# Turning decode keys and prompt key and value rows by VectorE blocks instead of TensorE transposes

## The chip, the cores and the metric

The kernel runs on one core of a Trainium2 chip. The metric is the device time of one execution in microseconds (us). TensorE does the matrix products and writes to PSUM; VectorE, ScalarE and GpSimd do the elementwise work; SyncE (SP in the profile) issues almost all DMAs of this part of the kernel, in one queue and in program order, and waits on semaphores between them.

## The reference, cut to what matters

One layer of a hybrid attention block is computed for a prompt of 2048 tokens and for 8 decode sequences of 16 new tokens, each with 1024 cached keys:

```
h = rmsnorm(x); proj = h @ w_in           # q, k, v, z, forget gate, merge gates
logits = q . k * HD**-0.5 + bias          # forgetting heads: cumulative log-forget; diff heads: table
p = softmax(masked logits);  out = p @ v
y = x + (sigmoid(ga)*(yf @ w_up_f) + sigmoid(gb)*(yd @ w_up_d)) @ w_o
returns y and the new k, v (and logf) rows of prompt and decode tokens
```

Two parts matter here. The new k and v are outputs with a token per row, while the projection leaves them with a feature per partition and a token per column; they have to be turned. And the cached keys of the decode sequences come from memory with a key per row, while the product q . k sums over the feature, which has to lie on the partitions; they have to be turned too.

## The kernel before, in words

`project` walks over one list, `EVENTS`, which every engine goes through in the same order, doing its own share of each event. The projection has two passes over the tokens (`PASSES`: 1024 columns in 2 chunks of 512, then 1152 columns in 3 chunks of 384). In each pass there are 49 column groups of 128 (`COLUMNS`): a forget-gate group, q k v of feature tiles 0 and 4, eight z, sixteen gate groups, then k v of the other six feature tiles, then their q. A chunk (event `M`) is 24 matmuls (lines 832, 836, 837: high and low parts of weights and activations) into one of two PSUM banks `acc`; event `V` evicts it (line 546 on VectorE for k and v, ScalarE for the others). `LW` loads the weights of a group two groups ahead, `W` splits them on ScalarE (line 579) and VectorE (line 648).

For a k or v group, event `T` turns the evicted columns in the next group's chunks: TensorE transposes 128 by 128 tiles into a PSUM buffer `turn` (line 845), VectorE copies them to `rows` (line 676), and `SR` stores `rows` (lines 385, 388). A feature tile has 8 tiles of tokens in the first pass and 9 in the second, for k and for v.

In the second pass the decode attention is laced in as 16 units, one every 7 chunks ("slots"). Unit n has 4 sequences and 128 features (two heads or two maps of 64). Its events:

- `U`: SP loads the keys of the 4 sequences (line 459), then queries, new keys and biases (lines 467 to 480).
- `K`, two a slot in four slots: TensorE turns 512 keys (four transposes, line 866), VectorE copies them to `kT` (line 750).
- `Q`: scores (line 879), eight products of 32 rows by 512 keys over 128 features and four of 32 by 16. The queries of one head are zero on the other head's features (`q_bd`).
- `E`, `PV`, `G`: exponentials turned, product with the values, merge.

The waits that the change touches are these: TensorE waits for the key load in `K` and for a free `turn` buffer in `turn_slot`; an eviction of group g waits for what reads the same half of `ev` two groups before (lines 523 to 530); SP waits in `U` until the keys of the unit before are turned.

Of the kernel before, what the change touches and what calls it, by code (L numbers as in the profile page):

```python
# [13 lines left out]
ALU = mybir.AluOpType  # L14
# [64 lines left out]
def project(nc, d, keep, link):  # L79
# [18 lines left out]
    with ExitStack() as late:  # L98
# [3 lines left out]
        q_bd, kT_new = late_s.sb("q_bd", [P, SEQS, 2, DEC_SEQ]), late_s.sb("kT_new", [P, SEQS * DEC_SEQ])  # L102
# [13 lines left out]
    with ExitStack() as space:  # L116
# [10 lines left out]
        rows = s.sb("rows", [P, PASS_PROMPT[1], P])  # L127
# [35 lines left out]
    rows_stored, f_summed = s.sem("rows_stored"), s.sem("f_summed")  # L163
    F_LO = 32
    f_act, f_dve, lf_out, lf_stored = s.sem("f_act"), s.sem("f_dve"), s.sem("lf_out"), s.sem("lf_stored")
    past_in, past_turned, line_made, new_in, nckS_stored = (s.sem(n) for n in (
        "past_in", "past_turned", "line_made", "new_in", "nckS_stored"))
    bucket_in, rbw_made, wide_ready, wide_taken, wide_out, band_in, band_masked, band_stored = (s.sem(n) for n in (
        "bucket_in", "rbw_made", "wide_ready", "wide_taken", "wide_out", "band_in", "band_masked", "band_stored"))
    lfT_in, cum_step, nck_stored = s.sem("lfT_in"), s.sem("cum_step"), s.sem("nck_stored")  # L170
    k_in = [s.sem(f"k_in{b}") for b in range(SEQS)]
    small_in, v_in, sel_in, set_made = s.sem("small_in"), s.sem("v_in"), s.sem("sel_in"), s.sem("set_made")
    scored, added, maxed, weighed = (s.sem(n) for n in ("scored", "added", "maxed", "weighed"))
    v_inverted, v_summed, rows_made, merged, o_made, o_stored = (s.sem(n) for n in (
        "v_inverted", "v_summed", "rows_made", "merged", "o_made", "o_stored"))
# [7 lines left out]
    groups = lambda g: [(t0, min(4, tiles_of(pass_of(g)) - t0)) for t0 in range(0, tiles_of(pass_of(g)), 4)]  # L183

    def events():
# [48 lines left out]
        for n in range(UNITS):  # L234
# [5 lines left out]
            for b in range(SEQS):  # L240
                at(*slot(s0 + b), ("K", n, b, 0), ("K", n, b, 1))
# [9 lines left out]
        for g in range(2, NG):  # L251
            for c in range(len(chunks(g))):
# [26 lines left out]
    split_at, rows_at = {}, {}  # L279
    n_stored = [0, 0]  # L280
    stored_at = {}
    for ev_ in EVENTS:
# [5 lines left out]
        elif ev_[0] in ("H", "T", "K", "E") or ev_[:1] + ev_[2:] == ("F", 4):  # L288
# [3 lines left out]
        elif ev_[0] == "S":  # L292
# [4 lines left out]
            elif kind_of(g) in "qk":  # L297
                n = 1 - pass_of(g)
            n_stored[g % 2] += 16 * n
            stored_at[g] = n_stored[g % 2]  # L300
        elif ev_[0] == "SR":
            rows_at[ev_[1]] = sum(2 - pass_of(g) for g in rows_at) * 16 + 16 * (2 - pass_of(ev_[1]))
# [8 lines left out]
    S_SMALL, S_V = 16 * 11, 16 * 5  # L311
# [5 lines left out]
    def cache(name, n, b):  # L317
# [4 lines left out]
        return src[g * SEQS + b].rearrange("(t p) n -> p t n", p=P)[:, :, ft % 4 * P:ft % 4 * P + P]  # L322
# [14 lines left out]

    def sync(sp):
        for ev_ in EVENTS:
            what = ev_[0]  # L340
            if what == "X":
# [8 lines left out]
                elif t == 7:  # L350
                    sp.dma_start(rb[:], d["rel_bias"]).then_inc(bucket_in, 16)
                    sp.dma_start(hot[:], d["buckets"]).then_inc(bucket_in, 16)
                    for b in range(DEC_BATCH):
                        sp.dma_start(past[:, :, b, :], d["cache_fox_logf"][0, b].rearrange("(t p) h -> p t h", p=P)).then_inc(past_in, 16)
# [6 lines left out]
            elif what == "S":  # L361
# [9 lines left out]
                elif kind in "qk":  # L371
# [5 lines left out]
                    sp.dma_start(d[kind + "_lo"][ft, :, prompt_cols(p)], ev_lo[:, 0:n_p].bitcast(F32)).then_inc(split_stored, 16)  # L377
            elif what == "SR":
# [1865 lines left out]
```

## Time and profile before

| what | us |
|---|---|
| three runs, lowest, median, highest | 2682.9, 2684.1, 2690.7 |
| the profiled execution, span | 2681.3 |
| TensorE busy / weight loads | 2560.4 (95%) / 2055.5 (77%) |
| VectorE busy | 1396.2 (52%) |
| ScalarE busy | 939.4 (35%) |
| GpSimd busy | 392.6 (15%) |
| DMA, share of 16 engines (queue of SP) | 45.8% |

Of the profiled execution the page gives the span, from the first to the last instruction; the median of the runs stands 2.8 us above it. The first pass lasts from about 30 to 600 us, the second to about 1400 us, with the sixteen units between 604 and 1260 us; after that come the prompt's attention and the merge. A busy TensorE is not one that could not be faster: matmuls overlap, so the time from the start of one to the start of the next is what one costs.

### The profile page before, as it was taken

What the parts mean: (1) busy time and instruction counts of PE and PEld (TensorE: products, weight loads), DVE (VectorE), ACT (ScalarE), POOL (GpSimd) and SP (SyncE); (2) the same over time, 40 slices, a digit from 0 to 9 for tenths busy, and PEclk for the clock granted to TensorE, in tenths of its full rate; (3) what the DMA queues carried; (4) which work ended last, traced back from release to release, by engine and by line L of the source; (5) the groups of instructions that cost most, each with busy time, mean ns of one, the idle gap of its engine ahead of it and who ended that gap; (6) DMA issues with size and microseconds to landing.
All of it is one profiled execution on the core that took longest, in us unless ns stands there. A gap on an engine that the chain in (4) does not pass through costs nothing.

```text
span 2681.3 us, 35769 instructions
## 1 busy us (share of the span) xinstructions
PE 2560.4 (95%) x13969; PEld 2055.5 (77%) x13969; DVE 1396.2 (52%) x2235; ACT 939.4 (35%) x1837; POOL 392.6 (15%) x398
## 2 busy tenths in 40 slices
PE   7999999999999999999999899899989989999998
PEld 5788888888999999999985565565556556888897
DVE  5311124314443333344247788788878876655553
ACT  4123321112222222100115654664664666422221
POOL 1100001131100000011244203212311340100000
PEclk9999999999999999999989999999999999999999
DMA  4543334548876677674934045054152422544432
GB/s 134 163 128 110 110 100 135 146 136 220 224 202 183 181 189 198 174 205 135 244 114 92 23 109 126 5 123 104 31 120 49 90 67 83 183 141 133 134 123 93
DMA packets 401352, 352.52 MB, mean 131 GB/s; under 512 B 45121, under 2 KB 364553, under 8 KB 395001
## 3 DMA queue, kind: packets, MB, share of 16 engines
q1 hardware_dynamic: 392048, 331.61, 45.8%
q0 software_dynamic: 9136, 18.63, 2.1%
q8 instruction: 111, 1.82, 0.3%
q14 instruction: 57, 0.46, 0.1%
HBM read 249.71 MB, written 100.19 MB: 130 GB/s over the span
## 4 chain that ended last, share of the span: by engine, by line
PE 81%; DVE 7%; ACT 5%; issue 3%; DMA 2%; SPq 1%; POOL 1%; DVEq 0%; ACTq 0%; POOLq 0%
PE p_acc L832 14%; PE p_acc L837 14%; PE p_acc L836 14%; PE a_op L2074 5%; PE a_sb L2049 4%; PE a_sb L2050 3%; PE a_op L2071 3%; PE a_sa L2027 2%; PE a_sa L2030 2%; PE e_U L1391 2%; PE p_turn L866 2%; PE e_U L1392 2%; PE e_U L1393 2%; ACT a_e L1887 2%; PE a_sa L2028 2%
## 5 line engine op out<-in xcount | busy, mean ns | idle before, releaser
L832 PE MATMUL p_acc<-p_h_hi,p_w_hi 128*128 128x384 f32 (+1 forms) x1960 | 718.1, 366 | 1.4 <-DVE p_h_lo L662 1.4
L837 PE MATMUL p_acc<-p_h_hi,p_w_lo 128*128 128x384 f32 (+1 forms) x1920 | 687.1, 358 | 0.0
L836 PE MATMUL p_acc<-p_h_lo,p_w_hi 128*128 128x384 f32 (+1 forms) x1920 | 686.4, 358 | 0.0
L1918 DVE TENSOR_REDUCE a_nmax<-a_sa 128x1 f32<-128x1024 f32 (+7 forms) x384 | 347.0, 910 | 130.1 <-PE a_sa L2032 43.9
L1887 ACT ACTIVATE a_e<-a_sb 128x512 f32<-128x512 f32 (+3 forms) x640 | 310.6, 533 | 281.7 <-PE a_sb L2050 185.2
L832 PEld LDWEIGHTS p_acc<-p_h_hi,p_w_hi 128*128 128x128 f32 x1960 | 369.7, 189 | 35.8 <-issue 4.0
L837 PEld LDWEIGHTS p_acc<-p_h_hi,p_w_lo 128*128 128x128 f32 x1920 | 361.0, 188 | 30.5
L836 PEld LDWEIGHTS p_acc<-p_h_lo,p_w_hi 128*128 128x128 f32 x1920 | 361.8, 188 | 28.7
L2049 PE MATMUL a_sb<-a_q,a_k 128*128 128x512 f32 (+2 forms) x640 | 277.0, 436 | 21.1 <-ACT a_e L1887 18.1
L648 DVE TENSOR_TENSOR p_w_lo<-p_raw,p_w_hi 128x1024 fp32r<-128x1024 f32 x96 | 129.2, 1346 | 228.6 <-ACT p_w_hi L579 228.5
L2050 PE MATMUL a_sb<-a_q,a_k 68*128 68x512 f32 (+2 forms) x640 | 237.5, 374 | 0.0
L559 POOL TENSOR_SCALAR p_ev_hi<-p_ev 128x896 fp32r<-128x896 f32 (+1 forms) x32 | 33.7, 1052 | 1234.7 <-DVE p_ev L546 1003.9
L2049 PEld LDWEIGHTS a_sb<-a_q,a_k 128*128 128x128 f32 x640 | 124.3, 194 | 109.3 <-ACT a_e L1887 52.1
L579 ACT CAST p_w_hi<-p_raw 128x1024 fp32r<-128x1024 f32 x98 | 102.4, 1045 | 300.0 <-PE p_acc L837 241.6
L1854 ACT ACTIVATE a_sa<-a_sa,a_nmax 128x1024 f32<-128x1024 f32 (+4 forms) x192 | 162.3, 846 | 50.8 <-DVE a_nmax L1918 49.6
L2027 PE MATMUL a_sa<-a_k,a_q 128*128 128x512 f32 (+4 forms) x320 | 132.0, 414 | 41.0 <-ACT a_sa L1854 40.9
L546 DVE COPY p_ev<-p_acc 128x384 f32<-128x384 f32 (+1 forms) x80 | 48.8, 610 | 226.5 <-PE p_acc L837 226.5
L2071 PE MATMUL a_op<-a_w,a_v 128*128 128x512 f32 (+3 forms) x320 | 148.0, 544 | 1.3 <-ACT a_o_raw L1846 0.8
L539 ACT ACTIVATE p_ev<-p_acc 128x384 f32<-128x384 f32 (+1 forms) x80 | 42.7, 534 | 298.5 <-PE p_acc L837 298.1
L2074 PE MATMUL a_op<-a_e,a_v 128*64 128x512 f32 (+3 forms) x640 | 144.5, 565 | 2.9 <-issue 2.9
L2050 PEld LDWEIGHTS a_sb<-a_q,a_k 68*128 68x128 f32 x640 | 124.7, 195 | 23.2 <-issue 10.1
L1990 DVE TENSOR_TENSOR a_run<-a_run,a_e 128x1024 f32<-128x1024 f32 (+3 forms) x128 | 137.1, 1071 | 0.6
(230 smaller groups left out, 3707.4 us busy)
## 6 DMA issues: line engine op xcount, KB each, us to landing
p_raw<-in_w_in SPq DMA_DIRECT2D x98, 512.0 KB, 5.4
s_k_raw<-in_cache_fox_k SPq DMA_DIRECT2D x32, 512.0 KB, 7.1
s_v_raw<-in_cache_fox_v SPq DMA_DIRECT2D x32, 512.0 KB, 6.3
s_k_raw<-in_cache_diff_k SPq DMA_DIRECT2D x32, 512.0 KB, 7.0
s_v_raw<-in_cache_diff_v SPq DMA_DIRECT2D x32, 512.0 KB, 6.4
a_q<-scratch_q_hi SPq DMA_DIRECT2D x32, 512.0 KB, 13.3
a_k<-scratch_k_hi SPq DMA_DIRECT2D x32, 512.0 KB, 15.2
e_pair<-scratch_gT SPq DMA_DIRECT2D x80, 192.0 KB, 2.7
```

The source lines that it names most:

```text
L832: nc.tensor.matmul(acc[a % 2][:, 0:n], hi, h_hi[p][:, k, at:at + n], start=(k == 0), stop=False)
L836: nc.tensor.matmul(acc[a % 2][:, 0:n], hi, h_lo[p][:, k, at:at + n], start=False, stop=False)
L837: last = nc.tensor.matmul(acc[a % 2][:, 0:n], lo, h_hi[p][:, k, at:at + n], start=False, stop=(k == DK - 1))
L1854: nc.scalar.activation(scores_of(ev[1]), scores_of(ev[1]), ACT.Exp, bias=nmax[:, b % 2, c, col:col + 1], accum_out=total[:, b % 2, c, col: ...
L1887: nc.scalar.activation(e[:, u % E_SLOTS, m, cols], sb_[m][:, cols], ACT.Exp).then_inc(e_made, 1)
L1918: nc.vector.tensor_reduce(nmax[:, b % 2, c, col:col + 1], scores_of(ev[1]), axes, ALU.max, negate=True).then_inc(a_maxed, 1)
L1990: nc.vector.tensor_tensor(sum_, sum_, now, ALU.add).then_inc(e_added, 1)
L2027: nc.tensor.matmul(out, q1[z][m][:, qs], k1[z][m][:, k0:k0 + wide], start=True, stop=False)
L2049: nc.tensor.matmul(out, k1[z][m][:, ks], q1[z][m][:, qs], start=True, stop=False)
L2050: nc.tensor.matmul(out, k2[z][m][0:ROW_C + 2, ks], q2[z][m][0:ROW_C + 2, qs], start=False, stop=True).then_inc(b_scored, 1)
L2071: last = nc.tensor.matmul(op[:, cols], v[z][:, kt, :], w[:, u % W_SLOTS, cols], start=(kt == 0), stop=final)
L2074: last = nc.tensor.matmul(op[m * HD:(m + 1) * HD, cols], v[z][:, kt, m * HD:(m + 1) * HD], e[:, u % E_SLOTS, m, cols], start=(kt == 0), st ...
```

## The change

The key load of a unit becomes sixteen DMAs of 32 partitions: half h of the keys (512) and head or map m go to partitions 64h + 32m. VectorE's `transpose` turns every 32 by 32 block by itself, straight from `k_raw` to `kT`, so 64 features lie as two pieces j of 32 and the scores are summed over j in PSUM; the queries are laid out to match (`q_bd`, eight loads) and the new keys too (`kT_new`, two loads). For k and v groups the eviction itself turns the blocks: v straight from `acc` to `ev`, k to `rows` beside the copy to `ev`. The stores then go by four quadrants of 32 partitions each, in runs of 32 elements. Events `T` are gone, `SR` follows the k group itself, and v is stored by `S`.

```diff
-        k_raw = r_.sb("k_raw", [P, SEQS, KT, P])
+        k_raw = r_.sb("k_raw", [P, SEQS, 2 * KT, 2, 32])
-        kT = r_.sb("kT", [P, SEQS, PAST])
+        kT = r_.sb("kT", [P, SEQS, 2, PAST // 2])
...
-                if kind_of(g - 1) in "kv" and pass_of(g) == pass_of(g - 1):
-                    grp = groups(g - 1)
-                    if c < len(grp):
-                        out.append(("T", g - 1, c))
-                        if c + 1 == len(grp):
-                            out.append(("SR", g - 1))
+            if kind_of(g) == "k":
+                out.append(("SR", g))
...
+    def keys_of(n, b, h, m):
+
+        half = cache("k", n, b)[h * 512:(h + 1) * 512, m * HD:(m + 1) * HD]
+        return half.rearrange("(t p) (j c) -> p t j c", p=32, c=32)
+    def store_rows(sp, g, made, done):
...
+        for i in range(4):
+            part, col = slice(32 * i, 32 * i + 32), ft % 4 * P + 32 * i
+            sp.dma_start(d[name + "_p"][prompt_cols(p), col:col + 32].rearrange("(t r) c -> r t c", r=32),
+                         made[part, 0:n_p].rearrange("r (t c) -> r t c", c=32)).then_inc(done, 16)
+            if p == 0:
+                sp.dma_start(d[name + "_s"][:, col:col + 32].rearrange("(t r) c -> r t c", r=32),
+                             made[part, n_p:n_p + P].rearrange("r (t c) -> r t c", c=32)).then_inc(done, 16)
...
-                else:
-                    sp.wait_ge(turned, turn_at["K", n - 1, SEQS - 1, 1] + 1)
                 for b in range(SEQS):
-                    sp.dma_start(k_raw[:, b], cache("k", n, b)).then_inc(k_in[b], 16)
+                    if n:
+                        sp.wait_ge(k_turned, 2 * (SEQS * (n - 1) + b + 1))
+                    for h in range(2):
+                        for m in range(2):
+                            at = 64 * h + 32 * m
+                            sp.dma_start(k_raw[at:at + 32, b], keys_of(n, b, h, m)).then_inc(k_in[b], 16)
...
+        elif kind == "v":
+            last = nc.vector.transpose(dst, src)
         else:
+            if c == 0 and rows_before[g]:
+                eng.wait_ge(rows_stored, rows_before[g])
+            nc.vector.transpose(rows[:, at:at + n], src).then_inc(rows_made, 1)
             last = nc.vector.tensor_copy(dst, src)
...
+                _, n, b = ev_
+                dve.wait_ge(k_in[b], S_K * (n + 1))
+                if n:
+                    dve.wait_ge(scored, n)
+                for j in range(2):
+                    nc.vector.transpose(kT[:, b, j, :].rearrange("p (t r) -> p t r", r=32), k_raw[:, b, :, j, :]).then_inc(k_turned, 1)
...
+                for j in range(2):
+                    for h in range(2):
+                        half = slice(64 * h, 64 * h + 64)
+                        for b in range(SEQS):
+                            q = q_bd[half, j, b].rearrange("p m t -> p (m t)")
+                            nc.tensor.matmul(tab[b * 32:b * 32 + 32, h * 512:h * 512 + 512], q, kT[half, b, j, :],
+                                             start=(j == 0), stop=(j == 1))
```

On TensorE, a slot of the second pass with keys before; the eight transposes stand between two chunks of the projection (`p_acc`):

```order
L836 MATMUL p_acc<-p_h_lo,p_w_hi 128x384
L837 MATMUL p_acc<-p_h_hi,p_w_lo 128x384
L866 MATMUL p_turn<-p_ident,s_k_raw 128x128 x8
L832 MATMUL p_acc<-p_h_hi,p_w_hi 128x384
L836 MATMUL p_acc<-p_h_lo,p_w_hi 128x384
```

In the changed program no row of TensorE reads `s_k_raw`, and none `p_ev`. What is left of the unit's front part is the scores, here between two chunks in the changed program:

```order
L853 MATMUL p_acc<-p_h_hi,p_w_lo 128x384
L879 MATMUL p_tab<-s_kT,s_q_bd 32x512 x16
L884 MATMUL p_tab<-s_kT_new,s_q_bd 32x16 x8
L848 MATMUL p_acc<-p_h_hi,p_w_hi 128x384
L852 MATMUL p_acc<-p_h_lo,p_w_hi 128x384
```

Before, this row read `32x512 x8` and the next `32x16 x4`, with twice the features in each. On SP, the loads of one unit of the gate groups before (`s_k_raw` keys, `s_q_bd` queries, `s_add` biases, `p_raw` projection weights):

```order
L459 DMA s_k_raw<-in_cache_fox_k 128x8x128 x4
L467 DMA s_q_bd<-scratch_qT 64x4x16 x2
L469 DMA s_kT_new<-scratch_kT 128x64
L480 DMA s_add<-scratch_nckS 16x1040 x8
L368 DMA scratch_gT<-p_ev 128x1152
L360 DMA p_raw<-in_w_in 128x8x128
```

and the same unit in the changed program:

```order
L474 DMA s_k_raw<-in_cache_fox_k 32x16x64 x16
L487 DMA s_q_bd<-scratch_qT 32x4x16 x4
L489 DMA s_kT_new<-scratch_kT 32x2x64
L487 DMA s_q_bd<-scratch_qT 32x4x16 x4
L489 DMA s_kT_new<-scratch_kT 32x2x64
L500 DMA s_add<-scratch_nckS 16x1040 x8
L384 DMA scratch_gT<-p_ev 128x1152
L376 DMA p_raw<-in_w_in 128x8x128
```

Fifteen issues became 34 in front of the store and of the next weights. On VectorE, v then k groups of the first pass before (`p_w_lo` is the split of weights):

```order
L546 COPY p_ev<-p_acc 128x512
L676 COPY p_rows<-p_turn 128x512
L546 COPY p_ev<-p_acc 128x512
L676 COPY p_rows<-p_turn 128x512
L648 TENSOR_TENSOR p_w_lo<-p_raw,p_w_hi 128x1024
```

and a k group followed by a v group in the changed program:

```order
L568 STREAM_TRANSPOSE p_rows<-p_acc 128x512
L569 COPY p_ev<-p_acc 128x512
L568 STREAM_TRANSPOSE p_rows<-p_acc 128x512
L569 COPY p_ev<-p_acc 128x512
L671 TENSOR_TENSOR p_w_lo<-p_raw,p_w_hi 128x1024
L564 STREAM_TRANSPOSE p_ev<-p_acc 128x512
```

A k group keeps four instructions for its two chunks, a v group goes from four to two.

## Rows read from the trace of the kernel before

**Rows 1.** Stretches (first pass; one unit; last units): length, busy us, clock, DMA share

```profile
443.00:467.00 24.00, 24.00 (x118) 19.88 (x116) 10.83 (x14) 4.13 (x7) 3.07 (x2) 1.00 0.45 129
872.00:911.00 39.00, 38.76 (x313) 36.16 (x312) 12.46 (x20) 9.36 (x15) 0.00 (x0) 1.00 0.72 190
1196.00:1233.00 37.00, 36.64 (x306) 34.19 (x304) 16.58 (x30) 2.11 (x2) 5.88 (x4) 1.00 0.57 157
```

**Rows 2.** Groups by line and shape: busy us, mean ns, idle before and its releasers

```profile
L866 PE MATMUL p_turn<-p_ident,s_k_raw 128*128 128x128 f32 x512 | 71.2, 278 | 9.6 <-DVE s_kT L750 4.0 <-DVE s_eT L770 3.5 <-DVE p_rows L676 1.6
L845 PE MATMUL p_turn<-p_ident,p_ev 128*128 128x128 f32 x272 | 42.6, 272 | 0.0
...
L879 PE MATMUL p_tab<-s_kT,s_q_bd 128*32 128x512 f32 x256 | 30.8, 598 | 0.0
L750 DVE COPY s_kT<-p_turn 128x512 f32<-128x512 f32 x128 | 82.7, 684 | 46.6 <-PE p_turn L866 44.9
L546 DVE COPY p_ev<-p_acc 128x512 f32<-128x512 f32 x32 | 22.1, 691 | 109.8 <-PE p_acc L837 109.8
```

**Rows 3.** Order of time, TensorE, a key slot: start us, us, line, what

```profile
910.32 1.03 PE L866 MATMUL p_turn<-p_ident,s_k_raw 128*128 128x128 f32 x8
911.11 0.42 PE L832 MATMUL p_acc<-p_h_hi,p_w_hi 128*128 128x384 f32 x1
...
911.72 0.34 PE L832 MATMUL p_acc<-p_h_hi,p_w_hi 128*128 128x384 f32 x1
...
912.24 0.34 PE L832 MATMUL p_acc<-p_h_hi,p_w_hi 128*128 128x384 f32 x1
```

**Rows 4.** Order of time, TensorE, a turn of the first pass

```profile
109.22 0.60 PE L845 MATMUL p_turn<-p_ident,p_ev 128*128 128x128 f32 x4
109.57 0.48 PE L832 MATMUL p_acc<-p_h_hi,p_w_hi 128*128 128x512 f32 x1
110.35 0.40 PE L832 MATMUL p_acc<-p_h_hi,p_w_hi 128*128 128x512 f32 x1
111.04 0.40 PE L832 MATMUL p_acc<-p_h_hi,p_w_hi 128*128 128x512 f32 x1
```

**Rows 5.** Order of time, TensorE, the scores of one unit

```profile
915.45 1.92 PE L879 MATMUL p_tab<-s_kT,s_q_bd 128*32 128x512 f32 x16
...
917.35 0.44 PE L832 MATMUL p_acc<-p_h_hi,p_w_hi 128*128 128x384 f32 x1
```

**Rows 6.** DMA in 24:30, 93.5:94.2 and 1180:1196 us: packets, MB, share

```profile
q1 hardware_dynamic: 8051, 0.34, 84.1%
...
q1 hardware_dynamic: 873, 0.03, 61.1%
...
q1 hardware_dynamic: 8437, 4.07, 97.1%
```

**Rows 7.** Order of time, SP's issues: small loads; one unit; and its weights

```profile
21.83 5.74 SPq L354 DMA_DIRECT2D t_past<-in_cache_fox_logf  x8
...
872.53 3.66 SPq L459 DMA_DIRECT2D s_k_raw<-in_cache_fox_k  x4
881.33 1.25 SPq L467 DMA_DIRECT2D s_q_bd<-scratch_qT  x2
883.26 3.67 SPq L480 DMA_DIRECT2D s_add<-scratch_nckS  x8
...
887.43 0.43 SPq L360 DMA_DIRECT2D p_raw<-in_w_in  x1
...
895.17 1.23 DVE L648 TENSOR_TENSOR p_w_lo<-p_raw,p_w_hi 128x1024 fp32r<-128x1024 f32 x1 [0.87 <-ACT p_w_hi L579]
```

**Rows 8.** Order of time, the first unit: loads, weights, the wait of TensorE

```profile
604.20 7.09 SPq L459 DMA_DIRECT2D s_k_raw<-in_cache_fox_k  x4
...
619.32 0.42 SPq L360 DMA_DIRECT2D p_raw<-in_w_in  x1
...
623.68 1.05 ACT L579 CAST p_w_hi<-p_raw 128x1024 fp32r<-128x1024 f32 x1 [6.41 <-DMA p_raw<-in_w_in]
...
631.30 1.11 PE L866 MATMUL p_turn<-p_ident,s_k_raw 128*128 128x128 f32 x4 [4.05 <-DVE s_kT L750]
```

More of the change, by code:

```diff
@@ L126, in project @@
         ev_hi, ev_lo = s.sb("ev_hi", [P, PASS_COLS[1]], F32R), s.sb("ev_lo", [P, PASS_COLS[1]], F32R)
-        rows = s.sb("rows", [P, PASS_PROMPT[1], P])
+        rows = s.sb("rows", [P, PASS_COLS[1]])
         stat = s.sb("stat", [P, 4, TILES])
@@ L182, in project @@
     evictor = lambda g: "act" if kind_of(g) in "qzg" else "dve"
-    groups = lambda g: [(t0, min(4, tiles_of(pass_of(g)) - t0)) for t0 in range(0, tiles_of(pass_of(g)), 4)]
     def events():
@@ L301, in project @@
         elif ev_[0] == "SR":
-            rows_at[ev_[1]] = sum(2 - pass_of(g) for g in rows_at) * 16 + 16 * (2 - pass_of(ev_[1]))
+            rows_at[ev_[1]] = 64 * (sum(2 - pass_of(g) for g in rows_at) + 2 - pass_of(ev_[1]))
     acc_user = {n: g for g, n in acc_at.items()}
@@ L528, in evict @@
                 eng.wait_ge(split_lo_made, split_at[g - 2])
-            if before in "kv":
-                eng.wait_ge(turned, turn_at["T", g - 2, len(groups(g - 2)) - 1] + 1)
         eng.wait_ge(summed, acc_at[g, c] + 1)
@@ L668, in vector @@
                 evict(dve, *ev_[1:])
-            elif what == "T":
-                g, grp = ev_[1:]
-                n = turn_at[ev_]
-                t0, n_t = groups(g)[grp]
-                if grp == 0 and rows_before[g]:
-                    dve.wait_ge(rows_stored, rows_before[g])
-                dve.wait_ge(turned, n + 1)
-                nc.vector.tensor_copy(rows[:, t0:t0 + n_t, :], turn[n % 3][:, 0:n_t * P]
-                                      .rearrange("p (t n) -> p t n", n=P)).then_inc(turn_taken, 1)
             elif what == "F":
@@ L838, in tensor @@
                 last.then_inc(summed, 1)
-            elif what == "T":
-                g, grp = ev_[1:]
-                pe.wait_ge(taken["dve"], taken_at[last_chunk(g)])
-                out = turn_slot(ev_)
-                t0, n_t = groups(g)[grp]
-                for t in range(n_t):
-                    last = nc.tensor.transpose(out[:, t * P:(t + 1) * P], ev[:, g % 2, (t0 + t) * P:(t0 + t + 1) * P], ident[:])
-                last.then_inc(turned, 1)
             elif what == "F" and ev_[2] == 4:
@@ L859, in tensor @@
                 link["attention"]["tensor"](pe, [ev_[1]])
-            elif what == "K":
-                _, n, b, half = ev_
-                if half == 0:
-                    pe.wait_ge(k_in[b], 16 * (n + 1))
-                out = turn_slot(ev_)
-                for t in range(4):
-                    last = nc.tensor.transpose(out[:, t * P:(t + 1) * P], k_raw[:, b, half * 4 + t, :], ident[:])
-                last.then_inc(turned, 1)
             elif what == "Q":
@@ L870, in tensor @@
                 pe.wait_ge(small_in, S_SMALL * (n + 1))
-                pe.wait_ge(turn_taken, turn_at["K", n, SEQS - 1, 1] + 1)
+                pe.wait_ge(k_turned, 2 * SEQS * (n + 1))
                 if n:
                     pe.wait_ge(weighed, n)
-                for c in range(3):
+                for j in range(2):
+                    for h in range(2):
+                        half = slice(64 * h, 64 * h + 64)
[3 more added lines that the diff above has]
+                                             start=(j == 0), stop=(j == 1))
+                for j in range(2):
                     for b in range(SEQS):
-                        q = q_bd[:, b].rearrange("p m t -> p (m t)")
-                        keys = kT[:, b, c * 512:(c + 1) * 512] if c < 2 else kT_new[:, b * DEC_SEQ:(b + 1) * DEC_SEQ]
-                        w = 512 if c < 2 else DEC_SEQ
-                        last = nc.tensor.matmul(tab[b * 32:b * 32 + 32, c * 512:c * 512 + w], q, keys, start=True, stop=True)
+                        q = q_bd[0:HD, j, b].rearrange("p m t -> p (m t)")
+                        last = nc.tensor.matmul(tab[b * 32:b * 32 + 32, PAST:KEYS], q, kT_new[:, j, b * DEC_SEQ:(b + 1) * DEC_SEQ],
+                                                start=(j == 0), stop=(j == 1))
                 last.then_inc(scored, 1)
```

91 lines of the change are left out of this document (46 added, 45 removed).

## The prediction

> **What bounds the kernel now.** I read the busy share of the stretches first, then the groups of TensorE by line and shape, then TensorE in order of time where it does what the change takes away, and last the DMAs and SP's issues.
>
> In a stretch of the first pass TensorE is busy for 24.00 of 24 us, in a unit of the second for 38.76 of 39, among the last units for 36.64 of 37, each at a granted clock of 1.00, the level of 2.4 GHz [rows 1]. VectorE is busy there for 10.83, 12.46 and 16.58 us, the DMAs for 0.45, 0.72 and 0.57. So TensorE sets the pace of both passes, and what leaves its queue there should leave the time, provided that the work that takes its place fits on VectorE (a third busy in a unit) and on the DMAs (nearly three quarters: the tight one).
>
> **Term A: the key transposes go.** The mean of 278 ns [rows 2] isn't their price, since they overlap. In order of time eight of them start at 910.32 and the next product at 911.11: 0.79 us; the first three products behind take 0.61 (911.11 to 911.72) where the next three take 0.52 [rows 3], so the overlap costs 0.09 more. That is 0.88 for eight, 0.11 each, and 512 of them (two instructions a tile) make 56.3 us. Of the 9.6 us in which TensorE idled in front of them [rows 2], 4.05 are one wait in the first unit [rows 8], told under term D; the rest, 5.6, goes. A = -61.9 us.
>
> **Term B: the events T go.** Four stand at 109.22, the next product at 109.57: 0.35; the first three products behind take 0.78 against 0.69 for the next three [rows 4]. With the 0.09 that is 0.44 for four, 0.11 each as before; 272 of them: B = -29.9 us. They had no idle time [rows 2].
>
> **Term C: the scores.** Sixteen wide instructions, and the narrow ones, take from 915.45 to 917.35, 1.90 us [rows 5], though the mean of a wide one is 598 ns [rows 2]: four sequences, in four column blocks of 32, run beside each other. The change makes 32 of them, each with half the rows. Instructions of rows 0-63 and of rows 64-127 could also run side by side, and the 32 then take what 16 took, but for some 0.2 us of more narrow ones: 16 units, +3.2 us. If row halves don't overlap, a unit pays nearly another 1.75 us, +28 in all. No row shows matmuls in different rows overlapping, so these are the bounds. Less than nothing isn't to be had, since the count of columns per row isn't smaller. I take +3.2: four instructions that share no part of the array do overlap here, and two more that share none are the nearest case. The Trainium skill, TensorE: Matmul & The Clock Gate, Rules for kernel authors, says that small tiles in distinct row and column groups run at once; by that it is the lower bound, and rows 5 agree for the columns; for the rows no row here shows it.
>
> **VectorE.** A unit has eight transposes of 128x512 in place of eight copies of 684 ns [rows 2]. No such transpose stands in the trace of before. Reading SBUF instead of PSUM it might take 0.55 us, and with twice the passes 1.37, so -1 to +5.5 us a unit. A unit has 39 us and VectorE 12.46 of work in it: hidden either way. A v group loses two instructions of 0.69, a k group keeps its count, but both now stand between a full bank and its release: some 0.5 us later for 384 columns (0.69 x 384/512). The bank is needed again after the other bank's chunk, 24 matmuls of 0.17 us, 4.2 us: hidden. I count nothing; the cover goes only if VectorE is late by 3 us there.
>
> **DMAs.** Keys go in runs of 256 bytes where they had 512, rows in 128 where they had 512. Priced per packet from three stretches [rows 6]: 24 to 30 us, 8051 packets of 42 bytes, 0.841 x 6 x 16 / 8051 = 10.0 ns; 1180 to 1196, 8437 of 482, 0.971 x 16 x 16 / 8437 = 29.5 ns; and short writes, 873 of 34 bytes, 7.8 ns. A line through the first two gives 13.8 ns for 128 bytes, 19.5 for 256, 30.8 for 512. The keys of a unit are then 8192 x 19.5 / 16 = 10.0 us of all DMA engines instead of 4096 x 30.8 / 16 = 7.9. A unit has 0.72 x 39 = 28.1 us of DMA [rows 1]; it becomes 30.2 in 39 - 3.9 = 35.1, a share of 0.86. A group's rows in the first pass: 4096 x 13.8 / 16 = 3.5 us instead of 1024 x 30.8 / 16 = 2.0. All of this lies beside TensorE: nothing. If a short packet cost as much as a long one (29.5 ns, the upper end) the cover would be gone: a rival below. A rule speaks against the change: the Trainium skill, DMA: Bandwidth & Descriptors, Specifications, wants 512 bytes for the line rate and says that below it the engine reads, modifies and writes. The rows show short packets cheaper each, 10.0 ns against 29.5, though dearer per byte, so they agree with the half of it on the rate; by the rule's other half the time would be that of the third rival's lower price.
>
> **SP.** In a unit it issued 15 loads: keys 3.66 us, queries 1.25 for two, biases 3.67 for eight; now 34, of which 16 are keys and eight queries at 0.62 each, 5.0 us [rows 7] (small loads elsewhere: 8 in 5.74 us, 0.72 each). The keys, limited by the DMAs, hold SP for about 10. Everything behind waits in that queue: the store of a group and the next weights. Weights issued at 887.43 were split by 895.17 + 1.23 = 896.4 [rows 7] and used by the group that starts at 911.11 [rows 3]: 14.7 us of slack, against some 8 us (4.4 more behind the keys for queries and new keys, the rest for the keys themselves) of delay. Hidden for that group; stores, which free `ev`, have less, which is the second rival.
>
> **Term D: the first unit.** Here nothing was loaded ahead. SP's block went from 604.20 to 619.32, where the weights are issued [rows 8]; now it takes 10.0 + 5.0 + 1.2 (two `kT_new`) + 3.7 = 19.9, so they go at 624.1. The cast at 623.68 had waited for them [rows 8], 4.3 us after the issue; it then starts at 628.4, ends at 629.5, with the split (1.23) and two evictions of 0.5 before it all is done at about 632, when TensorE before went on too (631.30 + 1.11 = 632.4). So this unit gains nothing of A: 4 slots of 0.88, 3.5 us back. Its scores also wait for keys that land 2 to 3 us later and are turned behind that: about 3 us (bounds 0 and 8: all of the longer SP block and a transpose train that nothing hides, 5.5). D = +6.5 us.
>
> **Sum.** -61.9 - 29.9 + 3.2 + 6.5 = -82.1 us on the span of 2681.3: 2599.2. The median of the runs is 2.8 us above the span: 2602. About 0.3%, 8 us, can be told from no change by a measurement.
>
> **The rivals.**
>
> 1. Row halves of the scores don't overlap: +28 instead of +3.2 less what narrow ones share, about +27, 2629. For it: no row shows the overlap, and both halves write banks of one PSUM area; against it: the column blocks do overlap [rows 5].
>
> 2. SP's queue is late: a store of the gate groups, behind 34 issues instead of 15, lands 8 us later, an eviction waits for its half of `ev`, and TensorE for the bank. For it: issues of 0.6 to 0.7 us [rows 7] in one queue. Against it: the slack of 14.7 us of the weights. Where a unit's loads fall into a group's last chunk the store has only one chunk, 4.2 us, less to spare; a loss of 2 to 3 us in 12 to 16 units is 33: 2635.
>
> 3. Slower: the packets below 512 bytes are dear, and the DMAs bound the second pass. A unit's DMA time is 28.1 - 7.55 (4096 key packets at 29.5) + 0.512 x c (8192 packets over 16 engines at c ns) against 35.1 us; the break-even is c = 28.4. At c = 29.5, no cheaper than a long one, 16 units lose half a us, and the three last stretches with their rows (21 us before, of a pair of 9216 packets and a unit, 21 - 5.1 - 7.55 + 1.1 x c = 41 against 34) some 7 each: with stalls before the keys about +33, 2635. At 59, twice a long packet's price, a unit takes 20.5 + 30.2 = 50.7 instead of 35.1, 15.6 x 16 = 250, the last stretches about 40 more each, 120, and pairs of the first pass, 0.45 x 24 = 10.8, - 3.8 + 30.2 = 37.2 against 23 for six pairs, 85; less what spreads to neighbours about +420, 3020. It decides for slower than before from about 34 ns: a unit is then 2.9 us over (46 in all) and a last stretch 12 (36), together the 82 that the forecast gains. For it: no 256 byte run stands by itself in a stretch. Against it: 10.0 and 7.8 ns for short packets of both directions [rows 6].
>
> **How the numbers follow.** The forecast has 0.62; row halves 0.16, 2629; SP 0.12, 2635; dear packets 0.06, nearly all of it beyond the break-even; 0.04 for what I don't see. The forecast's own range is 2590 to 2620: terms A and B within 5% (5 us), D from 0 to +12, a gain of up to 5 where VectorE's idle v groups free banks earlier. To hold 8 in 10 the range has to take in the first rival and most of the second: 2588 to 2650. Slower than before is the dear packets and a little of the rest, 0.07; within 0.3% 0.03; faster 0.90.
>
> **What would show it.** On TensorE no transposes of `s_k_raw` and `p_ev`, and products back to back where they stood (A, B). The scores: from their first instruction to the next product 1.9 to 2.1 us (C), or 3.7 (rival 1). The mean of a transpose on VectorE near 0.7 us; over 1.4 would be outside its bounds. A DMA share in unit stretches near 0.86; at 0.97 and more, with TensorE idle in front of products whose weights are late, rival 3. TensorE idle behind evictions that wait for stores, once a unit: rival 2. In the first unit a wait of about 3 us more before the scores (D). The projection should end some 80 us earlier; what follows should not change. I am wrong if TensorE's idle time in the second pass grows by more than 15 us, or if its busy time falls by less than 80.

## The result, and the profile after

The changed kernel takes 2668.95 us (median of four runs, 2663.64 to 2670.56) against 2684.34: a ratio of 0.993, interval 0.992 to 0.995. It is faster by 15 us where 82 were forecast, and the time lies above the range. The profiled execution has a span of 2667.5 us, 13.8 less than before.

The busy shares of three stretches as in [rows 1], and of two longer ones in which the time was lost (columns as there: after the length TensorE, its weight loads, VectorE, ScalarE, GpSimd, the granted clock, the DMA share, GB/s), first of the changed kernel:

```profile
443.00:467.00 24.00, 24.00 (x109) 19.91 (x108) 8.48 (x12) 4.03 (x6) 3.89 (x2) 1.00 0.62 156
872.00:911.00 39.00, 38.58 (x323) 36.24 (x322) 14.60 (x22) 12.03 (x17) 0.00 (x0) 1.00 0.93 220
1196.00:1233.00 37.00, 31.61 (x270) 29.66 (x271) 15.05 (x26) 4.26 (x5) 3.83 (x2) 0.88 0.82 187
600.00:800.00 200.00, 164.62 (x1323) 152.51 (x1325) 78.35 (x120) 36.38 (x50) 17.24 (x8) 0.91 0.89 202
1120.00:1240.00 120.00, 102.30 (x829) 96.18 (x828) 43.35 (x77) 10.89 (x13) 13.82 (x7) 0.91 0.83 170
```

and of the kernel before, the last two:

```profile
600.00:800.00 200.00, 193.42 (x1485) 181.13 (x1487) 89.06 (x137) 41.98 (x56) 17.11 (x8) 0.99 0.80 215
1120.00:1240.00 120.00, 118.92 (x964) 111.85 (x963) 56.39 (x94) 10.90 (x13) 17.02 (x8) 1.00 0.70 194
```

In the first pass TensorE is as full as it was, and in the units that lie beside gate groups (872 to 911) too. Among the first and the last units, most of which meet groups of k, v and q, it now stands idle for 35 of 200 us and 18 of 120, and its clock fell: 0.91 in the mean. The DMA share rose there (0.80 to 0.89, 0.70 to 0.83), but the bytes per second fell (215 to 202, 194 to 170). The prediction's last sign of being wrong is met: TensorE's idle time grew by 28.8 us in the first of these stretches and by 16.6 in the second.

The new work, grouped by shape, and the scores of one unit in order of time, answer to [rows 2] and [rows 5]:

```profile
L766 DVE STREAM_TRANSPOSE s_kT<-s_k_raw 128x512 f32<-128x512 f32 x128 | 81.7, 680 | 6.0 <-DMA s_k_raw<-in_cache_fox_k 5.9
L564 DVE STREAM_TRANSPOSE p_ev<-p_acc 128x512 f32<-128x512 f32 x16 | 11.5, 716 | 53.5 <-PE p_acc L853 53.5
```

```profile
904.17 1.95 PE L879 MATMUL p_tab<-s_kT,s_q_bd 64*32 64x512 f32 x32
905.91 0.29 PE L884 MATMUL p_tab<-s_kT_new,s_q_bd 64*32 64x16 f32 x16
906.13 0.44 PE L848 MATMUL p_acc<-p_h_hi,p_w_hi 128*128 128x384 f32 x1
```

A transpose on VectorE takes what the copy took, 680 ns against 684; the 32 products of half the rows take 906.13 - 904.17 = 1.96 us where 16 took 1.90.

Now one of the waits, followed backwards. On TensorE, VectorE, ScalarE and SP in order of time, with the idle time before an instruction and its releaser in brackets:

```profile
663.63 0.48 PE L919 MATMUL p_tab<-s_sel,s_o_rows 128*64 128x64 f32 x4 [9.72 <-DVE s_o_rows L798]
664.04 0.69 PE L848 MATMUL p_acc<-p_h_hi,p_w_hi 128*128 128x384 f32 x1
```

```profile
659.20 1.22 DVE L671 TENSOR_TENSOR p_w_lo<-p_raw,p_w_hi 128x1024 fp32r<-128x1024 f32 x1 [13.87 <-ACT p_w_hi L602]
...
663.17 0.41 DVE L798 TENSOR_SCALAR s_o_rows<-p_tab,s_stat,s_coef 128x128 f32<-128x128 f32 x1
```

```profile
658.12 1.04 ACT L602 CAST p_w_hi<-p_raw 128x1024 fp32r<-128x1024 f32 x1 [21.10 <-DMA p_raw<-in_w_in]
```

```profile
620.61 0.89 SPq L376 DMA_DIRECT2D p_raw<-in_w_in  x1
621.55 15.80 SPq L474 DMA_DIRECT2D s_k_raw<-in_cache_fox_k  x16
637.45 1.86 SPq L487 DMA_DIRECT2D s_q_bd<-scratch_qT  x4
639.35 0.43 SPq L489 DMA_DIRECT2D s_kT_new<-scratch_kT  x1
639.82 1.86 SPq L487 DMA_DIRECT2D s_q_bd<-scratch_qT  x4
641.72 0.43 SPq L489 DMA_DIRECT2D s_kT_new<-scratch_kT  x1
642.20 3.66 SPq L500 DMA_DIRECT2D s_add<-scratch_nckS  x8
645.90 4.13 SPq L348 DMA_DIRECT2D out_fox_k_p<-p_rows  x4
650.12 0.67 SPq L392 DMA_DIRECT2D scratch_k_hi<-p_ev_hi  x1
650.84 0.44 SPq L393 DMA_DIRECT2D scratch_k_lo<-p_ev_lo  x1
651.32 1.07 SPq L376 DMA_DIRECT2D p_raw<-in_w_in  x1
```

TensorE is idle for 9.72 us because VectorE sits 13.87 us in front of the split of the weights (L671), with all that stands behind it; the split waits for the cast, the cast 21.10 us for the weights, and these were issued at 651.32, 30.7 us after the weights before them. A group lasts some 14 us. In between SP never rests: keys 15.80, small loads 8.4, rows 4.13. There are six such waits in the units, of 5.5 to 10.7 us; in each VectorE sits in front of the split of weights that came late, for 10.9 to 14.6 us. A seventh loss, of 7 us, is another one: the attention waits for its first load. And the price of the idle time is more than itself: the first products behind it take 0.69 and 0.52 us, not 0.34, at a granted clock of 0.50, the lower level, after TensorE had been idle:

```profile
664.00:667.00 3.00, 3.00 (x12) 2.96 (x10) 3.00 (x7) 0.00 (x0) 0.00 (x0) 0.50 0.64 172
```

What the DMA engines did meanwhile: the stretch of the key issues, and that of the 18 small loads, in the unit above and in the next but one:

```profile
622.00:637.00 15.00, 14.04 (x110) 12.71 (x110) 10.16 (x21) 4.88 (x7) 3.84 (x2) 0.91 1.09 234
638.00:646.00 8.00, 8.00 (x51) 7.94 (x50) 3.71 (x7) 0.00 (x0) 0.00 (x0) 1.00 0.49 96
682.00:693.00 11.00, 11.00 (x68) 10.90 (x67) 5.91 (x11) 1.05 (x1) 4.91 (x2) 1.00 1.15 186
694.00:702.00 8.00, 8.00 (x109) 7.30 (x107) 2.30 (x6) 0.00 (x0) 0.00 (x0) 1.00 0.39 69
```

While keys are issued the engines are full (1.09 and 1.15) and SP is held; while SP then issues small loads one by one they are half empty (0.49 and 0.39). In one queue the two times add up. (A share over 1 means that the recorded times of packets overlap.)

### The profile page after: what moved, and what is told of

It reads as the page before. It is cut to its first block, busy times and chain, and to the rows that moved or that the text cites. A ratio compares the mean times of both kernels' runs of the same rounds, so it can differ in the third digit from the quotient of the medians.

```text
span 2667.5 us, 35257 instructions
## 1 busy us (share of the span) xinstructions
PE 2492.8 (93%) x13569; PEld 1988.1 (75%) x13569; DVE 1364.1 (51%) x2195; ACT 938.5 (35%) x1837; POOL 392.5 (15%) x398
## 3 DMA queue, kind: packets, MB, share of 16 engines
q1 hardware_dynamic: 577392, 332.17, 50.8%
q0 software_dynamic: 9136, 18.63, 2.1%
## 4 chain that ended last, share of the span: by engine, by line
PE 66%; SPq 13%; DVE 6%; ACT 5%; issue 4%; DMA 4%; POOL 1%; DVEq 0%; ACTq 0%; POOLq 0%
PE p_acc L848 10%; PE p_acc L853 10%; PE p_acc L852 10%; PE a_op L2080 5%; SPq L474 5%; PE a_sb L2055 4%; PE a_sb L2056 3%; PE a_op L2077 3%; PE a_sa L2033 2%; PE a_sa L2036 2%; PE e_U L1397 2%; PE e_U L1398 2%; PE e_U L1399 2%; SPq L348 2%; ACT a_e L1893 2%
## 5 line engine op out<-in xcount | busy, mean ns | idle before, releaser
L671 DVE TENSOR_TENSOR p_w_lo<-p_raw,p_w_hi 128x1024 fp32r<-128x1024 f32 x96 | 122.1, 1271 | 393.9 <-ACT p_w_hi L602 393.5
L582 POOL TENSOR_SCALAR p_ev_hi<-p_ev 128x896 fp32r<-128x896 f32 (+1 forms) x32 | 39.1, 1221 | 1216.1 <-DVE p_ev L569 974.2
L2056 PEld LDWEIGHTS a_sb<-a_q,a_k 68*128 68x128 f32 x640 | 125.2, 196 | 23.2 <-issue 10.1
L2033 PEld LDWEIGHTS a_sa<-a_k,a_q 128*128 128x128 f32 x320 | 61.7, 193 | 99.0 <-ACT a_sa L1860 77.8
L1397 PE MATMUL e_U<-e_y_hi,e_up_hi 128*128 128x384 f32 (+1 forms) x384 | 128.5, 335 | 4.6 <-DVE e_t L1333 2.4
```

The source lines that it names most:

```text
L1397: nc.tensor.matmul(out, hi, y_hi[:, ft, 0:width(c)], start=(k == 0), stop=False)
L2033: nc.tensor.matmul(out, q1[z][m][:, qs], k1[z][m][:, k0:k0 + wide], start=True, stop=False)
L2056: nc.tensor.matmul(out, k2[z][m][0:ROW_C + 2, ks], q2[z][m][0:ROW_C + 2, qs], start=False, stop=True).then_inc(b_scored, 1)
```

## The experiments

Two theories. Theory 1: SP, which issues in order, has too many DMAs between one load of weights and the next. Theory 2: the short packets need too much time of the DMA engines. Each kernel ran beside the kernel before, three rounds. The third to fifth columns say how far ahead of the kernel before TensorE was at the last product of the first pass, of the unit stretch (third chunk of group 39, at 1263 us before) and of the projection, from the starts of these products in the two traces. A trace is of one execution; that of f3 took 2621.8 us, 13 more than its median, so f3's three columns are low.

| kernel | us | ratio (interval) | first pass | units | projection |
|---|---|---|---|---|---|
| the change | 2669.0 | 0.993 (0.992, 0.995) | 14.2 | 25.4 | 18.5 |
| e1 keys only | 2661.9 | 0.992 (0.990, 0.995) | 0.6 | 22.5 | 22.5 |
| e2 rows only | 2670.3 | 0.994 (0.992, 0.996) | 12.3 | 22.7 | 15.3 |
| e3 keys, few issues | 2654.0 | 0.989 (0.986, 0.991) | 13.2 | 38.5 | 30.8 |
| e4 keys, long runs | 2643.4 | 0.985 (0.982, 0.987) | 12.8 | 50.9 | 43.5 |
| f3 keys and queries as before | 2608.6 | 0.971 (0.970, 0.973) | 12.1 | 79.0 | 70.2 |
| f5 rows, few issues, long runs | 2647.0 | 0.986 (0.984, 0.987) | 13.6 | 42.8 | 38.1 |
| f4 rows, long runs | 2648.1 | 0.986 (0.984, 0.987) | 12.5 | 34.1 | 31.2 |
| f1 weights early | 2646.1 | 0.986 (0.984, 0.987) | 14.2 | 45.7 | 42.2 |
| f2 small loads by GpSimd | 2618.6 | 0.976 (0.974, 0.977) | 13.4 | 69.8 | 62.1 |
| h1 keys by GpSimd | 2647.6 | 0.986 (0.984, 0.988) | 13.2 | 42.8 | 34.7 |
| g1 f1 and f2 | 2602.5 | 0.970 (0.968, 0.971) | 12.7 | 86.7 | 81.9 |
| g2 f2, keys in 4 DMAs | 2633.3 | 0.981 (0.980, 0.982) | 13.9 | 61.8 | 55.7 |
| g3 f1 and g2 | 2618.8 | 0.976 (0.974, 0.977) | 13.0 | 70.8 | 65.8 |
| h2 g1 and h1 | 2615.5 | 0.974 (0.973, 0.976) | 14.5 | 75.3 | 70.8 |

**e1, e2: one half each.** e1 takes the rows back to TensorE, e2 the keys:

```diff
-            last = nc.vector.transpose(dst, src)
...
+            last = nc.tensor.transpose(out[:, t * P:(t + 1) * P], ev[:, g % 2, ...], ident[:])
```

```diff
-                    nc.vector.transpose(kT[:, b, j, :]..., k_raw[:, b, :, j, :])
...
+                    last = nc.tensor.transpose(out[:, t * P:(t + 1) * P], k_raw[:, b, half * 4 + t, :], ident[:])
```

> Keys turned by VectorE as in the changed kernel; k and v rows turned by TensorE and stored in 512-byte runs as before. In the changed kernel TensorE gains as forecast in every key slot (0.88 us) and every turn (0.44 to 0.49 us), but some 62 us are given back in waits between 600 and 800 and between 1120 and 1320 us, where the units meet groups of k, v and q. Theory 1 (SP): the 34 issues of a unit and their waiting for room in the queue hold the next weights, and VectorE's split of these stands in front of the evictions. Theory 2 (packets): the short packets of keys and rows fill the DMA engines there. If the keys alone cause the waits: 2669 + 30 (the turns are back) = 2699, slower than before. If the row stores are a part of it: the 30 is balanced by some 30 us of waits less, about 2665.

> Rows turned by VectorE as in the changed kernel; keys loaded in 512-byte runs and turned by TensorE as before. The turns alone are worth 30 us: if row stores in 128-byte runs do no harm by themselves, 2654 (both theories, with the keys as the culprit). If they alone cause the waits, 2680 or more.

Keys alone are no slower than the whole, so the rows' 30 us are eaten up when both are there; rows alone keep 14. Neither half is harmless, neither is the sole cause; e1 came out as forecast for that case, e2 between its two forecasts. Of e2's loss 7.4 us lie between the units and the end of the projection, where the attention's first loads of keys queue with the last rows; e1, with long rows, loses nothing there. That the rows are the reason is not shown by a run of its own.

**e3, e4: issues and packets of the keys apart.**

```diff
-                            sp.dma_start(k_raw[at:at + 32, b], keys_of(n, b, h, m)).then_inc(k_in[b], 16)
+                    sp.dma_start(k_raw[:, b].rearrange("p t j c -> p t (j c)"), keys_of(n, b)).then_inc(k_in[b], 16)
```

```diff
+                            sp.dma_start(k_raw[at:at + 32, b].rearrange("p (t x) j c -> p t (x j c)", x=2), keys_of(n, b, h, m))...
```

> The changed kernel, with the keys of a unit loaded by 4 DMAs of 128 partitions x 16 runs of 256 bytes instead of 16 of 32 partitions: the same bytes and packets, 12 issues of SP less. Keys land in other places than they should, so the scores are other numbers; the work is the same. Theory 1: most of the 62 us of waits go, 2610 to 2630. Theory 2: nothing changes, 2660 to 2675.

> The changed kernel, with the keys of a unit loaded by the same 16 DMAs of 32 partitions, but in 8 runs of 512 bytes instead of 16 of 256: the same issues, half the packets. Keys land in other places than they should, so the scores are other numbers; the work is the same. Theory 2: a good part of the waits goes, 2620 to 2645. Theory 1: 2660 to 2675.

12 issues less a unit gain 15 us, half the packets 26. e3 fits neither theory's range, and e4, at the slow edge of theory 2's, leaves 40 us to find: each theory has a part.

**f1, f2, f3, f5.** f1 issues the loads of weights earlier, f2 the small loads to GpSimd, f3 gives the unit the loads of before, f5 the rows the stores of before:

```diff
-                    if g + 2 < NG:
-                        out.append(("LW", g + 2))
+                    if g == 2:
+                        out.append(("LW", 4))
+                elif c == 1 and g + 3 < NG:
+                    out.append(("LW", g + 3))
```

```diff
-                            sp.dma_start(q_bd[at:at + 32, j, :, m, :],
...
+                            pool.dma_start(q_bd[at:at + 32, j, :, m, :],
```

```diff
+                    sp.dma_start(k_raw[:, b].rearrange("p (t x) j c -> p t (x j c)", x=2), cache("k", n, b)...)
+                    sp.dma_start(q_bd[m * HD:(m + 1) * HD, m, :, m, :], d["qT"][ft, m * HD:(m + 1) * HD, tok]...)
```

```diff
+            sp.dma_start(dst.rearrange("(t r) c -> r t c", r=P), src.rearrange("r (t c) -> r t c", c=P)).then_inc(done, 16)
```

> The changed kernel; in the list of events the load of a group's weights stands one group earlier but two chunks (three groups ahead, in chunk 1, instead of two ahead in chunk 0), so that no loads of a unit stand in SP's queue between it and its use. Nothing else is changed, and no DMA gets shorter or fewer. Theory 1, sharpened: TensorE's waits come from weights that stand behind a unit's loads in SP's queue; VectorE's split of these weights stands in front of the evictions. Then the waits in the units go (56 of the 67 us counted by chunks) and those at the start of the attention stay (some 10): 2613, between 2605 and 2630. Theory 2 (the DMA engines are full, whatever the order): keys, values or stores come late in place of the weights, 2645 to 2669.

> The changed kernel with a unit's 18 small loads (8 of queries, 2 of new keys, 8 of biases) issued by GpSimd instead of SP: the same bytes and packets, 18 issues of SP less. Theory 1: SP is through with a unit some 8 to 9 us sooner and half the waits or more go, 2625 to 2645. Theory 2: 2655 to 2669.

> The changed kernel with a unit's loads as before in number and runs: 4 DMAs of 128 partitions in runs of 512 bytes for the keys, 2 for the queries, 1 for the new keys. Keys and queries land in other places than they should, so the scores are other numbers; the work of the engines is the same. Fewer issues (15 us) and longer runs (26 us) add up if each counts for itself: 2628, and some us less for the 7 other issues. If one covers the other: 2640.

> The changed kernel with a group's k or v rows stored by one DMA (two in the first pass) of 128 partitions in runs of 512 bytes, instead of four (eight) in runs of 128. The rows land in other places than they should; the work of the engines is the same. Keys alone were faster than the whole change though they lack the 30 us of the turns, so the row stores cost some 37 us: 2632. If they only seemed to (the turns give TensorE back time in which the DMAs catch up): 2655 to 2669.

f1 gains 23 us, 23 of the 56 and not all, and lies in theory 2's range; its trace says why. Its edit did less than was expected of it: in three of the five waits that are left, weights still stand behind a unit's loads in SP's queue (VectorE sits 14.45, 11.28 and 6.86 us in front of their split). In the other two an eviction waits for a store, which is the second rival's path:

```profile
696.73 1.23 DVE L673 TENSOR_TENSOR p_w_lo<-p_raw,p_w_hi 128x1024 fp32r<-128x1024 f32 x1 [11.28 <-ACT p_w_hi L604]
738.01 0.87 ACT L557 ACTIVATE p_ev<-p_acc 128x384 f32<-128x384 f32 x2 [15.48 <-DMA scratch_zT<-p_ev]
1179.81 0.58 DVE L570 STREAM_TRANSPOSE p_rows<-p_acc 128x384 f32<-128x384 f32 x1 [12.93 <-DMA out_fox_k_p<-p_rows]
```

f2 gains 50, more than was expected of it, with the same bytes. Its packets are not quite the same. The two queues, SP's and GpSimd's, of the whole execution (packets, MB, share of 16 engines), first of the change, then of f2:

```profile
q1 hardware_dynamic: 577392, 332.17, 50.8%
q0 software_dynamic: 9136, 18.63, 2.1%
```

```profile
q1 hardware_dynamic: 552304, 325.72, 50.8%
q0 software_dynamic: 18352, 25.07, 3.4%
```

A unit's small loads are (577392 - 552304) / 16 = 1568 packets on SP's queue and (18352 - 9136) / 16 = 576 on GpSimd's. At the 10.0 ns of a short packet [rows 6] the 992 are 0.6 us of all DMA engines a unit, by estimate; that is 10 us in all, and cannot be the 50. In f2's trace the stretch behind the key issues, half empty before, is full:

```profile
618.00:634.00 16.00, 14.36 (x117) 13.00 (x116) 10.01 (x21) 4.90 (x7) 5.18 (x10) 0.96 1.16 231
634.00:645.00 11.00, 11.00 (x123) 10.69 (x124) 3.71 (x7) 0.00 (x0) 8.06 (x11) 1.00 0.95 200
```

f3 gains 60, more than e3 and e4 together (41) and more than either forecast; it also has 7 small loads less, whose part no run separates. f5 gains 22, between its two forecasts.

**f4, g1, g2, g3.** f4 keeps the rows' issues and lengthens only their runs; g1 is f1 and f2; g2 is f2 and loads the keys of all four sequences with one DMA for each 32 partitions, tiles sorted to the halves by parity; g3 is g2 and f1.

```diff
+            sp.dma_start(d[name + "_p"][prompt_cols(p), col][i * n_q:i * n_q + n_q].rearrange("(t r) c -> r t c", r=32), ...)
```

```diff
+                        sp.dma_start(k_raw[at:at + 32].rearrange("p b t j c -> p (b t) (j c)"), keys_of(n, h, m)).then_inc(k_in[0], 16)
...
+                    if step:
+                        pe.wait_ge(half_scored, n + 1)
```

> The changed kernel with rows stored by four (eight) DMAs of 32 partitions as in the change, but in runs of 512 bytes instead of 128: the same issues, a quarter of the packets. The rows land in other places than they should. One DMA with long runs gave 22 us. Theory 1 (issues and their order in SP's queue): most of these 22 came from the three issues less, so 2658 to 2669 here. Theory 2 (packets): 2645 to 2650 again.

> Both edits of before that left SP's loads and packets as they were: weights one group earlier, and the 18 small loads by GpSimd. With GpSimd alone 2619, and some 16 us of waits are left in the units. If these are late weights: 2605 to 2612. If they are the DMA engines (busy through 600 to 800 us there, a share of 1.05): 2615 to 2622.

> The 18 small loads by GpSimd, and the keys of a unit in 4 DMAs of 32 partitions x 64 runs of 256 bytes instead of 16 (a tile of 32 keys goes to half 0 or 1 by its parity, and the scores are written back in order by strided columns, in twice as many products of half the width, with one wait between two steps): the same packets, 12 issues less, the right result. If issues still bind SP: 2602 to 2610. If the DMA engines bind now: 2615 to 2622, and more if the finer scores cost TensorE something (2 us a unit would be 32).

> Weights one group earlier, the small loads by GpSimd and the keys in 4 DMAs. If what is left in the units is SP's order and issues: 2598 to 2606, what the sum of the prediction came to with the waits away. If it is the DMA engines: 2612 to 2620.

f4 is as fast as f5 (2648.1 and 2647.0): by the time, the rows' cost is packets (and their room in the queue) and not issues. The two traces are less sure of it, with f5 8.7 us further ahead at the end of the units. g1 is the fastest, 2602.5 us: 0.970 of the kernel before. Of the waits in the units two are left, 1.9 and 2.7 us. Nor is SP held less by the keys there, it issues them in 211 us in all and in the change in 195; what changed is what stands behind them. g2 missed on the bad side by 11 us. The scores cost 2.32 us and more where they cost 1.95, some 6 us in all:

```profile
882.15 2.32 PE L888 MATMUL p_tab<-s_kT,s_q_bd 64*32 64x256 f32 x64
884.26 0.29 PE L895 MATMUL p_tab<-s_kT_new,s_q_bd 64*32 64x16 f32 x16
884.48 0.44 PE L853 MATMUL p_acc<-p_h_hi,p_w_hi 128*128 128x384 f32 x1
```

And the edit changed a wait: one semaphore now tells of the keys of all four sequences, so VectorE waits for the last of them. Its waits for keys between 590 and 1290 us, first of f2, then of g2 (us in all, times, longest):

```profile
DVE s_kT L769 <- DMA s_k_raw<-in_cache_fox_k: 9.1, 2, 4.7
```

```profile
DVE s_kT L771 <- DMA s_k_raw<-in_cache_fox_k: 33.5, 3, 17.5
DVE s_kT L771 <- DMA s_k_raw<-in_cache_diff_k: 6.3, 2, 4.1
```

So g2 doesn't show what 12 issues less are worth by themselves, and neither does g3, in which the same edit costs 16 us against g1 (2618.8). The rest of g2's loss lies after the projection, whose end to the attention's end took 882 to 895 us in these traces with no pattern that I found.

**h1, h2: who pays for the packets.** Keys by GpSimd, small loads left on SP (h1), and all of them by GpSimd with the weights early (h2):

```diff
-                            sp.dma_start(k_raw[at:at + 32, b], keys_of(n, b, h, m)).then_inc(k_in[b], 16)
...
+                            pool.dma_start(k_raw[at:at + 32, b], keys_of(n, b, h, m)).then_inc(k_in[b], 16)
```

> The changed kernel with a unit's 16 key loads issued by GpSimd, the 18 small loads left on SP: the same packets. The long runs gave 26 us, so packets matter; they can matter in two ways. Theory 1: SP is held by each load until there is room for its packets (some 190 us of key issues in all, as against 82 before), and the weights wait behind. Then taking the keys off SP removes this cost and that of their 16 issues, 2605 to 2622. Theory 2: the DMA engines have too little time for the short packets, whoever issues them: 2640 to 2660.

> Weights one group earlier, and a unit's keys and small loads all by GpSimd: the best version so far (2602.5) with the keys taken off SP too. There the waits in the units were already gone, so theory 1 has little left to give: 2596 to 2604. Theory 2: the same. If GpSimd's queue is slower at issuing key loads or lets its splits of q and k wait: 2605 to 2625.

h1 lies in theory 2's range: taking the keys off SP gives 21 us, not 50. On GpSimd's queue the profile counts them as fewer and longer packets than was expected, here in h1:

```profile
q1 hardware_dynamic: 442224, 298.59, 45.1%
q0 software_dynamic: 21424, 52.20, 7.8%
```

That is 768 packets a unit for 8448 on SP's queue. But the engines' time for a unit's keys hardly falls: (0.508 x 2667.5 - 0.451 x 2642.0) / 16 = 10.2 us left SP's queue, (0.078 x 2642.0 - 0.021 x 2667.5) / 16 = 9.4 came to GpSimd's. GpSimd issues 16 key loads in 10.4 us; SP's own DMAs are then held instead, the values 13.91 us in h1 (5.21 in the change) and four stores of rows 18.79 in h2. h2 is 13 us slower than g1, in the range forecast for a late GpSimd queue, but its one large wait (11.9 us) is for an eviction behind a store of v rows, on SP:

```profile
606.45 13.91 SPq L505 DMA_DIRECT2D s_v_raw<-in_cache_fox_v  x4
```

```profile
654.20 10.38 POOL L571 DMA_DIRECT2D s_k_raw<-in_cache_fox_k  x16 [0.29 <-POOL p_ev_lo L553]
```

```profile
617.92 18.79 SPq L350 DMA_DIRECT2D out_fox_k_p<-p_rows  x4
```

## Why the prediction was wrong

**What held.** Term B: TensorE was 14.2 us ahead at the end of the first pass, the 128 transposes there at 0.11 make 14.1. Term A: a key slot without waits is shorter by 0.88 us. Term C: 1.96 us a unit against 1.90, +1 us in all; the first rival fell. That small tiles in distinct row groups run at once, as the Trainium skill says (TensorE: Matmul & The Clock Gate, Why this matters for your kernels; the prediction gives the section another name), the trace now shows. VectorE's transposes lay within their bounds, and its work stayed hidden. Term D: the first unit lost 7.6 us where 6.5 were forecast, though the parts differ: 6.5 for the late weights (forecast 3.5) and 1.1 at the scores (3). g1, in which TensorE's work is the same, is 86.7 us ahead at the end of the units. Term A, term C as measured and the 235 of term B's 272 transposes up to there make 61.9 - 1.0 + 0.11 x 235 = 86.8, so the terms on TensorE were the right size. That g1's time is the forecast's 2602 is in part luck: g1 doesn't lose term D, and loses 8.9 us where the attention begins.

**What failed: SP and the DMAs, each counted at nothing.** The step that failed is the one that called SP's longer block of loads hidden, and the DMAs' time nothing. TensorE stood idle for 50 us in the six waits for weights, and with the slower products behind them and smaller waits the time lost against g1 in the units is 86.7 - 25.4 = 61 us. Three points of the reasoning were wrong.

First, the delay of the weights was worked out for one group and taken for all, and it was laid against the wrong deadline. For the gate group of the prediction the delay came as forecast: its weights were issued 5.9 us before the first chunk of the group ahead of it, and 2.6 us behind that in the change, 8.5 later, and next to nothing was lost. At the six waits they came 9 to 19 us later. For the wait shown above, issue and chunk before:

```profile
648.86 0.88 SPq L360 DMA_DIRECT2D p_raw<-in_w_in  x1
655.38 0.42 PE L832 MATMUL p_acc<-p_h_hi,p_w_hi 128*128 128x384 f32 x1
```

and the chunk in the change (the issue is the one at 651.32), with the first product that uses these weights:

```profile
643.03 0.42 PE L848 MATMUL p_acc<-p_h_hi,p_w_hi 128*128 128x384 f32 x1
670.67 0.34 PE L848 MATMUL p_acc<-p_h_hi,p_w_hi 128*128 128x384 f32 x1
```

From 6.5 us ahead of the chunk they went to 8.3 behind it. The prediction's slack of 14.7 us ends at the first product that uses the weights. Here the split was done at 660.42, 10.2 us ahead of that product, and TensorE had stood still all the same, since the split stands in VectorE's queue in front of the evictions. The slack that counts ends, at the latest, where the third chunk of the group ahead needs its bank: 9.7 us for the prediction's group, not 14.7. Term D had reckoned with just this, for the first unit alone. Five of the six waits come with the groups of k, v and q or right behind them, whose rows and split stores lie in the same queue; the sixth is among the z groups (787.80), where keys (12.92 us) and small loads (10.1) alone keep SP. The second rival named SP, but the stores, a loss of 2 to 3 us in 12 to 16 units, and gave it 0.12; it was the weights, 5.5 to 10.7 us in six places. The stores show in f1 and h2, once the weights go earlier.

Second, DMA time and SP time were each laid beside TensorE by itself: 30.2 us of DMA in 35.1, and some 20 us of SP. But SP is held while the engines are full, and the engines empty while it issues small loads; what counts is the sum, in order, between two loads of weights. The 18 small loads off SP were worth 50 us: a fact of issues and their place in SP's queue, not of bytes. The Trainium skill, Perfetto Trace Analysis, What "DMA-bound" means, lists the issuing engine's sequencer as a bound of its own beside the DMA engines; the runs agree, and here it is both in turn. The rule of its page DMA: Bandwidth & Descriptors, Rules for kernel authors, that spreading DMAs over issuers saves issue time and no engine time, fits too: 50 us for the small loads, whose cost is the issue, 21 for the keys, whose engine time stayed (10.2 and 9.4 us a unit).

Third, the packet price was perhaps a little low. In 684 to 693 us, nearly all packets keys of 256 bytes, the changed kernel's queue shows

```profile
DMA packets 6562, 1.65 MB, mean 184 GB/s; under 512 B 6560, under 2 KB 6560, under 8 KB 6560
```

With all 16 engines busy that is 9 x 16 / 6560 = 22 ns a packet, not 19.5: 11.3 us a unit instead of 10.0 (10.2 by the shares of h1 above). That is no rival 3 (break-even 28.4 ns), but with the second point each packet sits in the sum: half of the keys' packets were worth 26 us, three quarters of the rows' 21.

These gains don't add up: the single ones are measured while the other loads still hold the queue, f3 is more than its parts, and g1 gets the units' loss back with every key and row packet still there. How the 61 us split between issues and packets has no single answer.

**At the end of the projection** 6.9 us more go (25.4 to 18.5), where the attention waits for its first loads; all versions but e1 show this, 3 to 9 us net, g1 too. Early row stores would be the thing to try; it wasn't. Some 5 us more of the change's span, after the projection, I can't place.

## What to carry to other kernels

Price a change of loads by the queue that issues them: add up, in order, what one queue issues between two of its urgent DMAs (small ones at their issue time, large ones at the time the engines need), at the place where the other loads are densest, and compare that sum with the time the consumer gives. That time ends at the first instruction that stands behind the consumer in its engine's queue, not where the data is used. Small loads with no hurry were best placed in another engine's queue here; moving big ones there saved less. A DMA share of 0.9 with falling bytes per second was two states in turn here, full and half empty: look at it in stretches of 10 us.

## What the runs showed of the hardware

A DMA of 32 partitions x 4 runs of 64 bytes held SP as long (1.86 us for four, 0.46 each) as one of 16 rows x 4160 bytes (3.66 for eight). GpSimd issued the first kind in 0.55 us each and the key loads of 512 runs in 0.65 to 0.90 (all 256 of h1), while SP took 0.32 to 3.33 for one in the change. And after an idle stretch of 9 us TensorE ran the scores of a unit in 3.67 us instead of 1.95, at a granted clock of 0.50 (1160.2 to 1163.5), the lower level:

```profile
1160.21 3.67 PE L879 MATMUL p_tab<-s_kT,s_q_bd 64*32 64x512 f32 x32 [9.10 <-issue]
```
